# Stick-breaking heads in pairs: scores in two row tiles, values in two column tiles

## The chip, the cores and the metric

The kernel runs as one program on the eight cores of one Trainium2 chip. Each core computes 128 of the 1024 output rows and reads all weights itself; no data passes between cores. The metric is the device time of the slowest core, in microseconds (us). Engines are called as in the profile: PE (TensorE), DVE (VectorE), ACT (ScalarE), POOL (GpSimd) and SP (which here only issues transfers). Each has its own instruction queue and they meet at semaphores.

## What is computed

A decoder layer. `h = rms_norm(x) * (1 + scale1) + shift1` is projected; eight stick-breaking heads of 64 and four latent heads (128 plus 64 rotary) attend; both outputs are normed, mixed and projected, and a SwiGLU block follows. The change touches the stick-breaking heads:

```python
z = jnp.einsum('bthd,bshd->bhts', q[:, q0:kend], k[:, :kend]).astype(jnp.float32) * scale
log_beta = jax.nn.log_sigmoid(z)
log_1m = jnp.where(strict, jax.nn.log_sigmoid(-z), 0.0)
after = lax.cumsum(log_1m, axis=3, reverse=True) - log_1m
w = jnp.where(strict, jnp.exp(log_beta + after), 0.0)
outs.append(jnp.einsum('bhts,bshd->bthd', w.astype(v.dtype), v[:, :kend]))
...
mixed = jnp.concatenate([rms_norm(o_sb, out_norm_sb[l]), rms_norm(o_mla, out_norm_mla[l])], axis=-1)
```

A core's keys lie in reversed order, so that the running product over later keys is one scan from left to right.

## The kernel before, in words

Almost every product is made of three float32r matmuls, high by high, low by high and high by low (helper `three`, lines 1370 to 1372); ACT makes the high part and DVE the low part of each operand. The stages on PE, in order: modulation and keys (to about 105 us), values and queries (to 150 us), the latent pass (to 182 us: the projection to the 320 latent columns `low`, key tiles 0 to 3 and then 4 to 7, each over eight chunks `kt`), the stick-breaking heads with "side" work between them (to 263 us), the latent heads' softmax, context and output projection (to 311 us), the SwiGLU block.

A stick-breaking head `u` goes through a fixed chain over four engines:

- PE `stick_scores(u)`: two banks of 512 keys; for each the mask by identity matmuls (lines 1509, 1510, 1512) and three matmuls with the queries `QPH`/`QPL` as weights. A head has 64 dimensions; the other 64 partitions of its query tile are zero (POOL fills them, line 490), so a matmul spans 128 partitions.
- ACT `stick_omb(u)` and `stick_beta(u)`: sigmoid of minus and plus the scores (lines 663, 668).
- DVE `stick_scan(u)`: the running product (line 1126); `stick_product(u)`: times beta (line 1132).
- PE `stick_turn(u)`: eight transposes to banks 4 and 5 (line 1366); ACT `stick_copy(u)`: to `wT` (line 685).
- PE `stick_values(u)`: eight float32 matmuls with `wT` as weights, 64 columns of `VS` moving (line 1633), into bank 6.

Side items (`SIDE_SLOTS`) are the small steps of the latent heads: `qup` query up-projection, `ckT` transposed latents, `kv` key up-projection, `g` and `gs` the gate rows of the modulation, `qTn`, `qTr`, `krT` transposed queries and rotary keys. All use bank 7, so item n waits until ACT (`side_a`) and, where there is a low part or a gate, DVE (`side_v`) have read item n-1:

```python
                pe.wait_ge(sem["side_a"], side_a_count(SIDE[n - 1]))
                pe.wait_ge(sem["side_v"], side_v_count(SIDE[n - 1]))
```

The order of each engine's work is written out by hand; nothing is reordered. The stick output `o_sb` has queries in partitions; ACT squares it with a running sum (line 810), and four transposes (`mix_turn`) turn it for the output projection.

In the program's listing a matmul `ps<-a,b` has `b` as weights and `a` moving where `a` is the wider; 32x256 after it is rows by columns of the output.

Of the kernel before, what the change touches and what calls it, by code (L numbers as in the profile page):

```python
# [17 lines left out]
P = 128  # L18
# [27 lines left out]
EARLY_SLOT = [0, 1, 2, 3, 0, 2, 4, 3, 0, 2, 4, 0, 4, 0]  # L46
# [19 lines left out]
GATE_PIECES = [(172, 176, 180, 184), (112, 124, 116, 140), (124, 140, 128, 144), (128, 144, 132, 148)]  # L66
# [5 lines left out]
LOW_BANK = [2, 3, 4, 5, 0, 1, 6, 7]  # L72
# [8 lines left out]
SIDE_SLOTS = [[("qup", 0), ("qup", 1), ("ckT", 0)], [("ckT", 1), ("g", 0), ("gs", 0)], [("ckT", 2), ("ckT", 3), ("g", 1), ("gs", 1)], [("kv", 0), ("kv", 1), ("kv", 2)],  # L81
              [("kv", 3), ("kv", 4), ("kv", 5), ("g", 2), ("gs", 2)], [("kv", 6), ("kv", 7), ("qTn", 0)], [("qTr", 0), ("krT", 0), ("g", 3), ("gs", 3)], [("krT", 1)]]
SIDE = [item for slot in SIDE_SLOTS for item in slot]
# [45 lines left out]
def build(nc, io):  # L129
# [40 lines left out]
    raw_kb = [12, 28, 44, 188, 156]  # L170
    raw = [at(f"raw{s}", [P, CHUNK], F32, kb) for s, kb in enumerate(raw_kb)]
    WL = [at(f"WL{s}", [P, CHUNK], F32R, kb) for s, kb in enumerate(raw_kb)]
    WH = [at(f"WH{s}", [P, CHUNK], F32R, kb + 8) for s, kb in enumerate(raw_kb)]
# [25 lines left out]
    QPH = [at(f"QPH{e}", [P, SBH // 2, P], F32R, kb) for e, kb in enumerate((161, 169))]  # L199
    QPL = [at(f"QPL{e}", [P, SBH // 2, P], F32R, kb) for e, kb in enumerate((18, 25))]  # L200
# [68 lines left out]
    def stick_at(u):  # L269

        return 2 * ((u + 1) % 2)

# [5 lines left out]
    names = """cols_in small_in gates_in xq_in consts left_one q_zero qr_zero pow_done ms_done silu_done x_sq sq_add_a sq_add_b ssq_mm diag_done bc_mm bc_copied xr_done  # L278
# [10 lines left out]
    w_in = [ctx.enter_context(nc.semaphore(f"w_in{k}")) for k in range(5)]  # L289
# [35 lines left out]
    def stick_bank(u):  # L325
        return pair(stick_at(u))
# [13 lines left out]
    def _(sp):  # L340
# [21 lines left out]
        def load_early(i):  # L362
            name, n = EARLY_CHUNKS[i]
            s = EARLY_SLOT[i]
            before = [k for k in range(i) if EARLY_SLOT[k] == s]
            if before:
                sp.wait_ge(*early_used(before[-1]))
            elif s == 4:

                sp.wait_ge(sem["ada2_acc"], N_ADA2)  # L370
            sp.dma_start(raw[s][:, 0:width(i)], io["w_" + name][n]).then_inc(w_in[s], 16)
# [50 lines left out]

        def load_late(j):
# [3 lines left out]
            elif s == 0:  # L427
                sp.wait_ge(*early_used(I_UK))
                sp.wait_ge(sem["s_qk"], SBH)
# [27 lines left out]
    def _(pool):  # L457
# [28 lines left out]
        pool.wait_ge(sem["q_mm"], 1)  # L486
        for e in range(2):
            o = slice(SBD * (1 - e), SBD * (2 - e))
            for k, q in enumerate((QPH[e], QPL[e])):
                G.memset(q[o, :, :].bitcast(F32), 0.0).then_inc(sem["q_zero"], 1)  # L490

                pool.wait_ge(sem["q_zero"], 2 * e + k + 1)
# [60 lines left out]
    def _(act):  # L553
# [96 lines left out]
        act.wait_ge(sem["q_zero"], 4)  # L650
        for e in range(2):
            o = slice(SBD * e, SBD * (e + 1))
            A(QPH[e][o, :, :], four(ps[o, 6, :]), ACT.Copy).then_inc(sem["qp_h"], 1)
        split(10)
        act.wait_ge(sem["turn_mm"], 2)
        for kt in range(3):
            A(cqT[0][:, kt, :], ps[:, 7, kt * P:(kt + 1) * P], ACT.Copy, scale=cols[:, C_QA + kt:C_QA + kt + 1]).then_inc(sem["cqT_h"], 1)

        def stick_omb(u):
            act.wait_ge(sem["s_qk"], u + 1)  # L660
# [1234 lines left out]
```

## Time and profile before

| | |
|---|---|
| runs | 414.08, 416.2, 444.3 us; median 416.2 |
| profiled execution | 416.29 us, of which the slowest core's span is 414.5 us |
| spans of the cores | 407.7, 414.0, 414.5, 411.6, 413.3, 410.4, 409.3, 408.5 us |
| busy on core 2 | PE 375.4, PE weight load 305.7, DVE 277.8, ACT 205.1, POOL 44.8 us |
| chain that ended last | PE 79%, DVE 7%, ACT 5%, issue 5%, DMA 2% |

Core 2 is the slowest and the one the rows come from where no other is named. A span runs from a core's first to its last instruction; the rest of a run's time lies around it. Busy time of PE is the union of its matmuls, whose modelled ends overlap the next one's start: what a group costs is read from start to start. "Issue" is idle time that the profile gives to no releaser.

### The profile page before, as it was taken

The numbers are of one execution on the slowest core, as the hardware profiler recorded it, in microseconds if no ns is written. First come the engines' busy times: TensorE is split into PE (matmuls) and PEld (weight loads), VectorE is DVE, ScalarE is ACT, GpSimd is POOL, SyncE is SP. The second block draws the span as 40 slices with busy tenths as digits, with TensorE's granted clock in tenths as the row PEclk, the third lists the DMA queues.
The fourth block names the chain that finished last, engine by engine and source line by source line (L and its number), as shares of the span: only waits on it lengthen the run. The fifth ranks groups of instructions, "written<-read, shape, count | busy, mean of one in ns | idle before, by whom it ended". The sixth has DMA issues, their size and how long they took to land.

```text
span 414.5 us, 5267 instructions; the slowest of 8 cores (407.7 to 414.5 us)
## 1 busy us (share of the span) xinstructions
PE 375.4 (91%) x2099; PEld 305.7 (74%) x2099; DVE 277.8 (67%) x305; ACT 205.1 (49%) x256; POOL 44.8 (11%) x45
## 2 busy tenths in 40 slices
PE   0779989999999999996899877999988999999995
PEld 0546767888888999984668563979966888888884
DVE  0462685979963324449678782466778999888973
ACT  3320524442051323456546562767668777787850
POOL 1000000000000020013670910210000000000000
PEclk9969998999999989999999995999999999999999
DMA  6999902877640772017263336004399999999951
GB/s 171 348 334 315 346 27 83 272 244 200 205 179 0 219 257 102 9 50 219 87 185 120 103 114 190 2 0 154 110 297 347 344 348 341 349 344 344 321 205 51
DMA packets 16456, 82.19 MB, mean 198 GB/s; under 512 B 2096, under 2 KB 2224, under 8 KB 10032
## 3 DMA queue, kind: packets, MB, share of 16 engines
q1 hardware_dynamic: 16432, 81.86, 60.4%
q8 instruction: 17, 0.28, 0.3%
q14 instruction: 7, 0.06, 0.1%
HBM read 81.33 MB, written 0.52 MB: 197 GB/s over the span
## 4 chain that ended last, share of the span: by engine, by line
PE 79%; DVE 7%; ACT 5%; issue 5%; DMA 2%; SPq 1%; POOL 0%; POOLq 0%; DVEq 0%; ACTq 0%
PE ps L1370 19%; PE ps L1372 19%; PE ps L1371 19%; PE ps L1366 5%; PE ps L1378 3%; PE ps L1501 3%; PE ps L1633 3%; PE ps L1601 2%; DMA x_in<-xT 2%; PE ps L1603 1%; PE ps L1407 1%; DVE left L1126 1%; DVE sq_sum L952 1%; PE ps L1487 1%; DVE x_in L939 1%
## 5 line engine op out<-in xcount | busy, mean ns | idle before, releaser
L882 DVE TENSOR_TENSOR dL<-draw,dH 128x2048 fp32r<-128x2048 f32 x36 | 81.1, 2288 | 9.7 <-ACT dH L570 9.7
L570 ACT ACTIVATE dH<-draw 128x2048 fp32r<-128x2048 f32 x36 | 67.4, 1915 | 6.7 <-DMA draw<-down 4.8
L1370 PE MATMUL ps<-WH,hH 128*128 128x512 f32 (+1 forms) x128 | 45.2, 354 | 0.0
L1371 PE MATMUL ps<-WL,hH 128*128 128x512 f32 (+1 forms) x128 | 44.9, 351 | 0.0
L1372 PE MATMUL ps<-WH,hL 128*128 128x512 f32 (+1 forms) x128 | 44.9, 351 | 0.0
L1370 PE MATMUL ps<-dH,h2H 128*128 128x512 f32 x88 | 35.4, 402 | 1.3 <-DVE h2L L1331 1.3
L1372 PE MATMUL ps<-dH,h2L 128*128 128x512 f32 x88 | 34.5, 392 | 0.0
L1371 PE MATMUL ps<-dL,h2H 128*128 128x512 f32 x88 | 34.3, 390 | 0.0
L878 DVE TENSOR_TENSOR WL<-raw,WH 128x2048 fp32r<-128x2048 f32 (+4 forms) x13 | 24.1, 1857 | 12.7 <-ACT WH L560 12.7
L597 ACT ACTIVATE hH<-x_in,mod 128x512 fp32r<-128x512 f32 x16 | 11.5, 723 | 41.9 <-DVE x_in L939 41.9
L480 POOL TENSOR_TENSOR rms<-ms,nhalf 128x1 f32<-128x1 f32 (+3 forms) x12 | 16.6, 1387 | 139.0 <-DVE ms L894 132.6
L560 ACT ACTIVATE WH<-raw 128x2048 fp32r<-128x2048 f32 (+4 forms) x14 | 21.3, 1528 | 11.7 <-DMA raw<-w_q 5.8
L1370 PE MATMUL ps<-hH,WH 128*128 128x512 f32 x64 | 26.8, 418 | 0.0
L1370 PEld LDWEIGHTS ps<-WH,hH 128*128 128x128 f32 x128 | 24.3, 190 | 2.6
L1371 PEld LDWEIGHTS ps<-WL,hH 128*128 128x128 f32 x128 | 24.3, 190 | 2.5
L1372 PEld LDWEIGHTS ps<-WH,hL 128*128 128x128 f32 x128 | 24.2, 189 | 2.5
L1372 PE MATMUL ps<-hH,WL 128*128 128x512 f32 x64 | 25.8, 403 | 0.0
L1371 PE MATMUL ps<-hL,WH 128*128 128x512 f32 x64 | 25.7, 401 | 0.0
L1378 PE MATMUL ps<-mask_own,identb 128*128 128x256 bf16 x84 | 13.9, 340 | 12.7 <-ACT sq L585 12.7
L1126 DVE TENSOR_TENSOR_SCAN left<-omb 128x1023 f32<-128x1023 f32 x8 | 19.9, 2483 | 6.4 <-ACT omb L663 6.4
L1378 PEld LDWEIGHTS ps<-mask_own,identb 128*128 128x128 bf16 x84 | 10.1, 123 | 15.6 <-issue 12.7
L1370 PEld LDWEIGHTS ps<-dH,h2H 128*128 128x128 f32 x88 | 16.5, 188 | 5.0 <-DVE dL L882 1.9
(269 smaller groups left out, 819.9 us busy)
## 6 DMA issues: line engine op xcount, KB each, us to landing
draw<-gu SPq DMA_DIRECT2D x22, 1024.0 KB, 12.1
draw<-down SPq DMA_DIRECT2D x11, 1024.0 KB, 14.1
ada<-ada SPq DMA_DIRECT2D x8, 1024.0 KB, 12.7
ada<-ada SPq DMA_DIRECT2D x16, 512.0 KB, 5.7
gate_w<-ada_g SPq DMA_DIRECT2D x16, 512.0 KB, 6.5
x_in<-xT SPq DMA_DIRECT2D x8, 512.0 KB, 10.4
draw<-wout SPq DMA_DIRECT2D x4, 1024.0 KB, 8.7
raw<-w_q SPq DMA_DIRECT2D x4, 896.0 KB, 6.4
```

What stands on the lines that cost most here:

```text
L480: G.tensor_tensor(rms[:, row, at0:at0 + n], ms[:, row, at0:at0 + n], nhalf[:, 0:n], ALU.pow).then_inc(sem["pow_done"], 1)
L560: A(WH[s][:, 0:width(i)], raw[s][:, 0:width(i)], ACT.Copy).then_inc(sem["w_h"], 1)
L570: A(late_high(j)[:], draw[j % NR][:], ACT.Copy).then_inc(sem["d_h"], 1)
L878: V.tensor_tensor(WL[s][:, 0:width(i)], raw[s][:, 0:width(i)], WH[s][:, 0:width(i)], ALU.subtract).then_inc(sem["w_l"], 1)
L882: V.tensor_tensor(dL[j % NR][:], draw[j % NR][:], late_high(j)[:], ALU.subtract).then_inc(sem["d_l"], 1)
L1126: V.tensor_tensor_scan(l[:, 1:S], x[:, 0:S - 1], x[:, 0:S - 1], 1.0, ALU.mult, ALU.bypass).then_inc(sem["s_scan"], 1)
L1366: return nc.tensor.transpose(out, src, ident[:])
L1370: mm(out, lhs[0], rhs[0], start=first, stop=False, skip_group_check=shared)
L1371: mm(out, lhs[0], rhs[1], start=False, stop=False, skip_group_check=shared)
L1372: return mm(out, lhs[1], rhs[0], start=False, stop=last, skip_group_check=shared)
L1378: mm(ps[:, bank, 0:2 * P], identb[:], mask_own[:].rearrange("p k n -> p (k n)"), start=True, stop=True)
L1501: last = mm(ps[:, b, 0:c.stop - c.start], l, w[:, kt % 2, c], start=(kt == 0 and k == 0), stop=(kt == KD - 1 and k == 2))
```

## The change

Two heads are handled at once. The queries are no longer zero-padded: `QPH` and `QPL` hold head 2i in partitions 0 to 63 and head 2i+1 in 64 to 127, and each score matmul uses one half (a row tile), the two heads alternating and writing to different banks. All four score banks of a pair are masked first. The values are turned: `VS` (64 columns) is the weight, `wT` (128 columns) moves, and the two heads write to partitions 0 to 63 and 64 to 127 of bank 6 (column tiles). The output is therefore already turned: `mix_turn(o_sb)` goes, and the sum of its squares is now taken by four matmuls with a column of ones. The first pair's scores stand in the latent pass after `kt` 2 (before, head 0's after `kt` 1), and head 0's transposes stand behind the pass instead of in it. Side items, gate transfers and their buffers, and latent banks are dealt out anew; the last query chunk has a raw buffer of its own.

```diff
-LOW_BANK = [2, 3, 4, 5, 0, 1, 6, 7]
+LOW_BANK = [4, 5, 2, 3, 4, 5, 6, 7]
...
-SIDE_SLOTS = [[("qup", 0), ("qup", 1), ("ckT", 0)], [("ckT", 1), ("g", 0), ("gs", 0)], [("ckT", 2), ("ckT", 3), ("g", 1), ("gs", 1)], [("kv", 0), ("kv", 1), ("kv", 2)],
-              [("kv", 3), ("kv", 4), ("kv", 5), ("g", 2), ("gs", 2)], [("kv", 6), ("kv", 7), ("qTn", 0)], [("qTr", 0), ("krT", 0), ("g", 3), ("gs", 3)], [("krT", 1)]]
+SIDE_SLOTS = [[[("qup", 0)], [("qup", 1), ("ckT", 0)], [("ckT", 1), ("g", 0), ("gs", 0), ("ckT", 2), ("ckT", 3)]],
+              [[("kv", 0)], [("kv", 1)], [("kv", 2), ("g", 1), ("gs", 1), ("kv", 3)]],
+              [[("kv", 4)], [("kv", 5)], [("kv", 6), ("g", 2), ("gs", 2), ("kv", 7), ("qTn", 0)]],
+              [[("qTr", 0)], [("krT", 0)], [("krT", 1), ("g", 3), ("gs", 3)]]]
...
@@ DVE, behind the latent pass @@
         stick_scan(0)
         stick_product(0)
         low_means(0)
+        stick_scan(1)
+        stick_product(1)
         latents_normed(0)
         low_squares()
         split(11)
...
+        low_sums()
+        low_means(1)
+        for i in range(SBH // 2 - 1):
+            stick_scan(2 * i + 2)
+            sides(SIDE_SLOTS[i][0])
+            stick_product(2 * i + 2)
+            stick_scan(2 * i + 3)
+            if i == 0:
+                latent_query_means()
+            sides(SIDE_SLOTS[i][1])
+            stick_product(2 * i + 3)
+            if i == 0:
                 latents_normed(1)
...
@@ PE @@
+            for e in range(2):
+                for hf in range(2):
+                    mask(2 * e + hf, hf, M_STRICT)
             for hf in range(2):
                 c = slice(BANK * hf, BANK * (hf + 1))
-                mask(b + hf, hf, M_STRICT)
-                last = three(ps[:, b + hf, :], (QPH[u % 2][:, u // 2, :], QPL[u % 2][:, u // 2, :]), (KH[:, u // 2, c], KL[:, u // 2, c]), False, True, shared=True)
+                for n, (q, k) in enumerate(((QPH, KH), (QPH, KL), (QPL, KH))):
+                    for e in range(2):
+                        o = slice(SBD * e, SBD * (e + 1))
+                        last = mm(ps[:, 2 * e + hf, :], q[o, i, :], k[o, i, c], start=False, stop=(n == 2), skip_group_check=True)
...
-                last = mm(ps[:, 6, u * SBD:(u + 1) * SBD], wT[u % 2][:, k * P:(k + 1) * P], VS[:, k, u * SBD:(u + 1) * SBD], start=(k == 0), stop=(k == NT - 1), skip_group_check=True)
+                for e in range(2):
+                    u = 2 * i + e
+                    last = mm(ps[SBD * e:SBD * (e + 1), 6, i * P:(i + 1) * P], VS[:, k, u * SBD:(u + 1) * SBD], wT[e][:, k * P:(k + 1) * P], start=(k == 0), stop=(k == NT - 1),
+                              skip_group_check=True)
...
+        for i in range(SBH // 2 - 1):
+            stick_scores(i + 1)
+            stick_turn(2 * i)
+            sides(SIDE_SLOTS[i][0])
+            stick_turn(2 * i + 1)
+            sides(SIDE_SLOTS[i][1])
+            stick_values(i)
+            sides(SIDE_SLOTS[i][2])
+        stick_turn(SBH - 2)
+        side("qTr", 0)
+        stick_turn(SBH - 1)
+        side("krT", 0)
+        key_turn(0)
+        stick_values(SBH // 2 - 1)
+        side("krT", 1)
+        key_turn(1)
+        side("g", 3)
         scores(0)
-        stick_values(SBH - 1)
+        side("gs", 3)
         key_turn(2)
...
-        mix_turn(o_sb)
+        pe.wait_ge(sem["o_sq"], 1)
+        for c in range(4):
+            last = mm(ps[:, 6, 0:1], junk[0][:, c * P:(c + 1) * P], ones[:, 0:1], start=(c == 0), stop=(c == 3))
+        last.then_inc(sem["mix_mm"], 1)
```

ACT follows the same order (`stick_omb`, `stick_copy`, side copies, `stick_beta`, twice a round), with both heads of pair 0 ahead of its squares of the latents.

How the PE queue stands in the middle of the stage, before: one head's scores, then a side item, the previous head's transposes and the values of the head before it (`QPH_137` is the tile of the odd heads).

```order
L1509 MATMUL ps<-mask_own,identb 128x128
L1510 MATMUL ps<-mask_past,identb 128x384
L1370 MATMUL ps<-KH,QPH_137 128x512
L1371 MATMUL ps<-KL,QPH_137 128x512
L1372 MATMUL ps<-KH,QPL_139 128x512
L1512 MATMUL ps<-mask_past,identb 128x512
...
L1366 MATMUL ps<-ident,low 128x128 x4
L1366 MATMUL ps<-ident,beta_142 128x128 x8
L1633 MATMUL ps<-VS,wT_146 128x64 x8
```

The same place in the changed program, pair 2's scores and pair 1's turns and values:

```order
L1492 MATMUL ps<-mask_own,identb 128x128
L1493 MATMUL ps<-mask_past,identb 128x384
L1495 MATMUL ps<-mask_past,identb 128x512
...
L1514 MATMUL ps<-KH,QPH 128x512 x2
L1514 MATMUL ps<-KL,QPH 128x512 x2
L1514 MATMUL ps<-KH,QPL 128x512 x2
...
L1349 MATMUL ps<-ident,beta_143 128x128 x8
...
L1349 MATMUL ps<-ident,beta_144 128x128 x8
...
L1620 MATMUL ps<-wT_146,VS 64x128
L1620 MATMUL ps<-wT_147,VS 64x128
```

The two heads' matmuls now alternate, and a pair has as many score and twice as many value instructions as one step of before had for one head.

The DVE queue behind the latent pass, before, from head 0's product to the low part of the first transposed latent (`ckTL`), for which the next side item on PE waits:

```order
L1132 TENSOR_TENSOR beta_142<-beta_142,left 128x1024
L1109 TENSOR_SCALAR ms<-ssx 128x4
L894 TENSOR_SCALAR ms<-ssx 128x4
L1117 TENSOR_TENSOR low<-low,rms 128x4x256
L1096 TENSOR_TENSOR low_sq_153<-low 128x1280
L878 TENSOR_TENSOR WL_82<-raw_77,WH_87 128x1152
L1102 TENSOR_REDUCE ssx<-low_sq_153 128x4 x2
L1109 TENSOR_SCALAR ms<-ssx 128x4
L894 TENSOR_SCALAR ms<-ssx 128x4
L1126 SCALAR_TENSOR_TENSOR left<-omb_141 128x1023
L1132 TENSOR_TENSOR beta_143<-beta_143,left 128x1024
L1153 SCALAR_TENSOR_TENSOR ckTL<-ps,cols,ckTH 128x512
```

The same in the changed program, from head 1's scan on (the first row):

```order
L1112 SCALAR_TENSOR_TENSOR left<-omb_142 128x1023
L1118 TENSOR_TENSOR beta_144<-beta_144,left 128x1024
...
L866 TENSOR_TENSOR WL_83<-raw_77,WH_89 128x1152
L1088 TENSOR_REDUCE ssx<-low_sq_154 128x4 x2
...
L1112 SCALAR_TENSOR_TENSOR left<-omb_141 128x1023
L1118 TENSOR_TENSOR beta_143<-beta_143,left 128x1024
L1112 SCALAR_TENSOR_TENSOR left<-omb_142 128x1023
L1166 TENSOR_REDUCE ssx<-qsq 128x4
L882 TENSOR_SCALAR ms<-ssx 128x4
L1141 SCALAR_TENSOR_TENSOR ckTL<-ps,cols,ckTH 128x512
```

Between the split of the query weights (`WL_83`, line 878 before) and `ckTL` there stood one scan and one product; now there are two scans, one product and the sums of the latent queries. Head 1's scan and product have moved ahead of that split.

## Rows read from the trace of the kernel before

**Rows 1.** Busy time by stretch of core 2; PEclk is the granted clock.

```profile
172.00:205.00 33.00, 28.99 (x194) 24.15 (x193) 21.93 (x23) 19.55 (x39) 10.23 (x7) 1.00 0.38 114
...
245.00:265.00 20.00, 15.72 (x91) 11.10 (x91) 8.53 (x9) 9.40 (x13) 0.00 (x0) 0.74 0.51 153
```

**Rows 2.** PE timeline (start, us, what): one head's scores, turns, values.

```profile
200.26 0.22 PE L1509 MATMUL ps<-mask_own,identb 128*128 128x128 bf16 x1
...
200.94 0.40 PE L1372 MATMUL ps<-KH,QPL 128*128 128x512 f32 x1
201.18 0.39 PE L1512 MATMUL ps<-mask_past,identb 128*128 128x512 bf16 x1
...
202.10 0.60 PE L1366 MATMUL ps<-ident,low 128*128 128x128 f32 x4
202.54 1.04 PE L1366 MATMUL ps<-ident,beta 128*128 128x128 f32 x8
203.41 1.90 PE L1633 MATMUL ps<-VS,wT 128*128 128x64 f32 x16
205.15 0.61 PE L1366 MATMUL ps<-ident,low 128*128 128x128 f32 x4
```

**Rows 3.** PE timeline around gate item g0, in four column tiles of 32.

```profile
195.66 1.92 PE L1601 MATMUL ps<-gate_w,silu_c 128*32 128x512 f32 x16 [1.74 <-issue]
197.51 2.00 PE L1633 MATMUL ps<-VS,wT 128*128 128x64 f32 x16
```

**Rows 4.** PE timeline of the latent pass: chunk 7 of the first half; scores of head 0.

```profile
163.41 0.39 PE L1370 MATMUL ps<-WH,hH 128*128 128x320 f32 x1
...
168.77 0.23 PE L1509 MATMUL ps<-mask_own,identb 128*128 128x128 bf16 x1
```

**Rows 5.** ACT timeline: first sigmoid of head 0, first and last of 16 square rows.

```profile
170.81 1.02 ACT L663 ACTIVATE omb<-ps 128x1024 f32<-128x1024 f32 x1 [6.24 <-PE ps L1372]
...
172.64 0.41 ACT L678 ACTIVATE junk<-low 128x256 f32<-128x256 f32 x1
...
176.59 0.19 ACT L678 ACTIVATION_READ_ACCUMULATOR junk<-low 128x1 f32 x1
```

**Rows 6.** DVE timeline from 165 us.

```profile
165.39 1.68 DVE L1089 COPY low<-ps 128x320 f32<-128x320 f32 x4
...
183.46 1.49 DVE L1096 TENSOR_TENSOR low_sq<-low 128x1280 f32<-128x1280 f32 x1 [3.29 <-ACT low L695]
184.87 1.35 DVE L878 TENSOR_TENSOR WL<-raw,WH 128x1152 fp32r<-128x1152 f32 x1
186.14 1.55 DVE L1102 TENSOR_REDUCE ssx<-low_sq 128x4 f32<-128x1024 f32 x2
...
188.03 2.29 DVE L1126 TENSOR_TENSOR_SCAN left<-omb 128x1023 f32<-128x1023 f32 x1
190.43 1.23 DVE L1132 TENSOR_TENSOR beta<-beta,left 128x1024 f32<-128x1024 f32 x1
```

**Rows 7.** Core 2 from 245 us: timeline of PE and of DVE.

```profile
245.90 1.90 PE L1633 MATMUL ps<-VS,wT 128*128 128x64 f32 x16
250.94 3.64 PE L1601 MATMUL ps<-gate_w,silu_c 128*32 128x512 f32 x16 [3.15 <-issue]
...
263.46 0.22 PE L1509 MATMUL ps<-mask_own,identb 128*128 128x128 bf16 x1
...
250.15 0.69 DVE L1163 TENSOR_TENSOR KRL<-ps,KRH 128x512 fp32r<-128x512 f32 x1
```

**Rows 8.** PE by stretch: busy, granted clock, DMA share, GB/s.

```profile
250.00:251.00 1.00, 0.06 (x4) 0.50 0.82 205
...
260.00:261.00 1.00, 1.00 (x10) 0.88 0.11 25
```

**Rows 9.** The item after g3 on core 0 (PE timeline).

```profile
252.92 1.12 PE L1603 MATMUL ps<-g_row,per_group 128*128 128x512 f32 x2 [0.71 <-ACT g_row L716]
```

**Rows 10.** The page, part 6: a gate piece (KB each, median us from issue to landing).

```profile
gate_w<-ada_g SPq DMA_DIRECT2D x16, 512.0 KB, 6.5
```

More of the change, by code:

```diff
@@ L288, in build @@
     gate_w_in = [ctx.enter_context(nc.semaphore(f"gate_w_in{n}")) for n in range(2)]
-    w_in = [ctx.enter_context(nc.semaphore(f"w_in{k}")) for k in range(5)]
+    w_in = [ctx.enter_context(nc.semaphore(f"w_in{k}")) for k in range(6)]
     d_in = [ctx.enter_context(nc.semaphore(f"d_in{k}")) for k in range(NR)]
@@ L325, in stick_bank @@
     def stick_bank(u):
-        return pair(stick_at(u))
+        return pair(2 * (u % 2))
     def context_at(n):
@@ L649, in _ @@
         act.wait_ge(sem["turn_mm"], 1)
[L650 to L653, printed above, removed]
+        A(QPH[:], four(ps[:, 6, :]), ACT.Copy).then_inc(sem["qp_h"], 1)
         split(10)
@@ L758, in context_high, with sides @@
             A(ctxH[:, d, 2 * P * hp:2 * P * (hp + 1)], context_at(n), ACT.Copy, scale=cols[:, C_KVA + d:C_KVA + d + 1]).then_inc(sem["ctx_h"], 1)
-        for u in range(SBH):
-            first, rest = SIDE_SLOTS[u][:1], SIDE_SLOTS[u][1:]
-            ahead = u in (2, 6)
-            if ahead:
-                side(*first[0])
-            if u < SBH - 1:
-                stick_omb(u + 1)
-            else:
-                stick_copy(u)
-            if not ahead:
-                side(*first[0])
-            if u < SBH - 1:
-                stick_beta(u + 1)
-            for item in first:
-                squares_of(*item)
-            if u == 0:
-                side(*rest[0])
-                side(*rest[1])
-                squares_of(*rest[0])
-            elif u == 2:
-                side(*rest[0])
-                stick_copy(u)
-                for item in rest[1:]:
-                    side(*item)
-            elif u < SBH - 1:
-                stick_copy(u)
-                for item in rest:
-                    side(*item)
-                    squares_of(*item)
-            if u == 1:
+        def sides(items):
+            for item in items:
+                side(*item)
+                squares_of(*item)
@@ L1073, in _ @@
         mean_square(CQ_ROW, 0, ssx[:, SS_CQ:SS_CQ + 1], 1, QR)
-        dve.wait_ge(sem["qp_h"], 2)
-        for e in range(2):
-            o = slice(SBD * e, SBD * (e + 1))
-            V.tensor_tensor(QPL[e][o, :, :], four(ps[o, 6, :]), QPH[e][o, :, :], ALU.subtract).then_inc(sem["qp_l"], 1)
+        dve.wait_ge(sem["qp_h"], 1)
+        V.tensor_tensor(QPL[:], four(ps[:, 6, :]), QPH[:], ALU.subtract).then_inc(sem["qp_l"], 1)
         powered()
@@ new lines, in sides @@
+        def sides(items):
+            for item in items:
+                side(*item)
+                key_sums(*item)
+        low_sums()
[9 more added lines that the diff above has]
+            stick_product(2 * i + 3)
+            if i == 0:
+                latents_normed(1)
+            elif i == 1:
@@ L1239, in key_low @@
+        side("krT", 0)
         def key_low(h):
@@ L1264, in _ @@
         key_low(0)
-        for item in SIDE_SLOTS[SBH - 1]:
-            side(*item)
+        side("krT", 1)
         key_low(1)
         maxima(0)
+        side("gs", 3)
         key_low(2)
```

214 lines of the change are left out of this document (94 added, 120 removed).

## The prediction

> **What bounds the kernel now.** I read the busy times by stretch first, then PE's timeline through the stage, then DVE's and ACT's for what PE waits on, then the clock. [rows 1] show a stage in which PE works 29.0 of 33 us and 15.7 of 20: PE sets the pace and yet stands still, and in the last stretch the granted clock is 0.74. [rows 2] give one step of the stage: a head's scores from 200.26 to 202.10 (1.84 us), its eight transposes 0.87, its values 1.74. [rows 7] show how PE waits there. It ends head 5's values at 247.80 and stands until 250.94; the row says "issue", but the gate item needs the low part of the rotary keys (`side_v`), which DVE begins at 250.15 and ends at 250.84, behind a scan and a product. In that stop the clock falls to 0.50 and is back only in the 261st us [rows 8]: the gate item takes 3.64 us where g0 took 1.92 [rows 3]. So this stage obeys two bounds, PE's work and the turn of bank 7 through ACT and DVE, and a long stop is paid twice. What follows the first latent scores at 263.46 is nearly all PE, and its weight transfers wait for PE's progress, so a shift there reaches the end whole.
>
> **The change, part by part.** All times are core 2's, at full clock until the clock's own term.
>
> *Scores.* A 512-column matmul follows the last by 0.24 us (200.94 to 201.18, [rows 2]); six are 1.41 of the 1.84, so masks are 0.43 a head. If the row tiles run side by side, a pair costs 0.86 + 6 x 0.24 = 2.3 us against 3.68; if they take turns, 0.86 + 12 x 0.24 = 3.74. No row here shows a row tile. The nearest is g0 in four column tiles [rows 3]: 16 instructions of 512 columns in 1.92 us, 0.12 each, half of what a full-width one of 512 columns costs. Column tiles do run together; I take the same of row tiles, 2.3, and 3.74 as the other end.
>
> *Values.* 16 rows take 1.74 a head, 0.11 each, with 64 columns moving and 128 of weights. Now 32 a pair move 128 columns with 64 of weights. By g0, four tiles at once cost 0.48 for 512 columns, so 128 columns cost 0.12 for all tiles together: 16 x 0.12 = 1.9 us a pair, or 16 x 0.11 = 1.75 at the present spacing; in turns 3.5, as now. I take 1.75.
>
> *Switches.* In one mode the next row starts 0.17 before the modelled end (203.41 against 203.58, [rows 2]); behind g0's column tiles only 0.07 before it (197.51 against 197.58, [rows 3]). A switch loses 0.1 us. The Trainium skill, "TensorEngine Tiling (Array Packing)", Key Properties, says that changing the tiling mode drains TensorE; the trace agrees, and by a full drain the sum would hold more of this than I put. Four switches a pair are 16; ten fall where PE waits anyway, six cost 0.6 together. Ends: 0 and 3 us (16 x 0.19, a matmul's whole overlap).
>
> *Latent pass.* Thirty-six matmuls lie between 163.41 and 168.77 [rows 4]: 0.149 each, 1.79 a chunk. The second half began at 165.2 into a free bank; now key tile 4 takes the bank of tile 0, which DVE has copied at 165.8 (1.68/4 each, [rows 6]). PE waits 0.65. Scores of pair 0: 165.85 + 3 x 1.79 = 171.2, to 173.5. The pass ends at 173.5 + 5 x 1.79 = 182.45, pair 1's scores at 184.75, head 0's transposes at 185.6, `qup` 0 (9 matmuls between 0.15 and 0.24) at 187.2, head 1's transposes at 188.1.
>
> *ACT and DVE behind it.* ACT starts 0.2 after the scores: four sigmoids at 0.915 (170.81 to 172.64 for two, [rows 5]) to 177.35, squares of the latents 4.14 to 181.5. DVE has head 0's product at 178.3 and then **waits for those squares**, since `low_means(0)` stands ahead of head 1's scan. From 181.5 it has, in order: means 0.4, scan 2.4, product 1.2, norm 1.2, squares 1.4, split 1.3 (that is 189.4, and `qup` 1 waits for it, 1.3 us of PE), sums and means 1.9, scan 2.4, product 1.2, scan 2.4, query sums about 1.1 (768 elements against 1024 and more in 1.55), `ckTL` 0.7: 17.6 us, to 199.1 [rows 6]. PE does `qup` 1, `ckT` 0 and the values of pair 0 to 193.9 and then needs that `ckTL` for `ckT` 1. **It stops for 5.2 us.** Before, DVE had it at 192.4 (190.43 + 1.23 + 0.7). Then `ckT` 1, g0, gs0, `ckT` 2 and 3 are 4.1 us of work and four passages through ACT and DVE at about 1.4: pair 2's scores start at 208.8.
>
> *Two rounds.* PE work of a round: scores 2.3, turns 1.75, four `kv` of six matmuls 5.6, values 1.75, gate 2.8: 14.2. Waits: values for the odd head's copy, behind five ACT steps, 1.8; g for a copy 0.8; gs for `g_row` 0.7; the last `kv` for DVE, with the latent queries ahead, 1.8: 19.3. Round 2 has a transpose more and no queries: 19.55. The end, two turns, three small transposes, two key turns, values and g3, is 8.5 of work and 3.0 of waits. First latent scores: 208.8 + 19.3 + 19.55 + 11.5 = 259.15, against 263.46.
>
> *Clock.* Before, PE stopped at 247.80, the clock was low by 250.5 and for ten us. A longer stop at 193.9 should do the same: low from about 197 to 207. In it lie g0 (+1.85) and part of gs0 (+0.35): +2.2. Ends: 0.4, as on core 0, where the next gate item was at full speed two us after g3 [rows 9], and 5, if pair 2's scores and turns are still in it.
>
> *The rest.* The zero fills on POOL and half of ACT's and DVE's query split go, beside a PE that is not waiting: 0. Between the first latent scores and the context head 7's values (1.74) make way for gs3 (0.93), but the second transposes then wait longer for the same key splits: 0. The sum of squares in eight rows of 0.11 for four transposes: +0.5, less 0.4 because the mix no longer waits on PE: +0.1. g3's four pieces start together 10.9 us before use; a piece lands in 6.5 [rows 10], so nothing if four of them need no more than 4 us beyond that; each us beyond is a us of PE. The output weights' transfers start behind them, and their first use comes after the whole softmax.
>
> Sum: 259.15 + 2.2 + 0.6 - 263.46 + 0.1 = -1.4. The profiled execution is 416.29, 0.1 above the median of the runs: **414.9 us**, no measurable change. The pairs take 12.5 us off PE (4 x 1.4 and 4 x 1.73) and end the old stop; the new stop, its clock and the rounds' waits take back nearly all.
>
> **Rivals.**
> - *No half clock* (or a stop under 3 us). For it: stops of 1.7 us left the clock alone [rows 3]. Against: the stop reckoned is longer than the one that dropped it. 414.9 - 2.2 = 412.7.
> - *Row tiles take turns*, so the pairing of scores does nothing. Only g0's column tiles speak against it. Pair 0's scores push the squares and all behind by 1.44, pair 1's hide behind the wait of `qup` 1, pairs 2 and 3 are on PE's path: +4.3, **419.2, slower than before**. The sign turns once two alternated matmuls take over 0.24 + 1.4/18 = 0.32 us.
> - *The half clock lasts* through the thinly filled stretch into pair 2: +3 to +5, 418 to 420.
> - *PE bound.* If DVE is not late, for it runs side items sooner than I string them, PE's 12.5 us come off and nothing returns: 403.8. For it speaks PE's 88% in [rows 1], against it the list on DVE, which is fixed in order.
>
> **How the numbers follow.** Forecast 0.43, no half clock 0.18, turns 0.14, lasting half clock 0.10, PE bound 0.12, others 0.03. The range 410 to 420.5 takes in all but PE bound, and turns with a lasting half clock together (0.03), and some of the small terms. Faster by over 2% (under 408; 2% is about what a measurement of this kernel can tell from no change) is PE bound and a little of a stop that is absent altogether: 0.14. Slower by over 2% (over 424.6) needs two of the bad cases: 0.05. Within: 0.81.
>
> **What would show it.** Right: alternated score rows 0.12 apart; PE standing some 5 us before the second `ckT` transposes, ahead of it a DVE without gaps from the means on; half clock behind it, and none at g3; first latent scores 1 to 2 us earlier. Wrong: score rows 0.24 apart; a much shorter stop there; first latent scores before 255 or after 266 us; g3 waiting for DMA.

## The result, and the profile after

The changed kernel takes **422.2 us** (median of 4 runs, 420.8 to 423.0) against 415.4 for the kernel before on the same chip (the median of its four): ratio **1.016, interval 1.011 to 1.022**. The forecast was 414.9, with 410 to 420.5 as its range. The kernel became slower where I forecast no change, and the time lies outside the range.

The profiled execution took 422.57 us. Its cores are not alike:

```profile
core 0: 409.9 us, clock 0.977
...
core 3: 419.1 us, clock 0.957
core 4: 410.4 us, clock 0.977
...
core 6: 420.6 us, clock 0.954
```

Cores 2, 3, 5 and 6 lie between 418 and 421 us, the others between 410 and 414. The slowest of eight sets the time.

PE timeline of core 6, the slowest: two score rows of pair 0, values of pair 0, the stop, gate item g0 and the items behind it, up to pair 2.

```profile
171.91 0.50 PE L1514 MATMUL ps<-KH,QPH 64*128 64x512 f32 x2
172.24 0.39 PE L1514 MATMUL ps<-KL,QPH 64*128 64x512 f32 x2
172.47 0.40 PE L1514 MATMUL ps<-KH,QPL 64*128 64x512 f32 x2
...
200.16 1.09 PE L1349 MATMUL ps<-ident,low 128*128 128x128 f32 x4 [5.67 <-issue]
203.51 3.64 PE L1586 MATMUL ps<-gate_w,silu_c 128*32 128x512 f32 x16 [2.26 <-issue]
207.86 2.07 PE L1588 MATMUL ps<-g_row,per_group 128*128 128x512 f32 x2 [0.71 <-ACT g_row L709]
210.76 1.09 PE L1349 MATMUL ps<-ident,low 128*128 128x128 f32 x4 [0.83 <-issue]
213.46 1.09 PE L1349 MATMUL ps<-ident,low 128*128 128x128 f32 x4 [1.61 <-ACT ckTH L698]
214.34 0.31 PE L1492 MATMUL ps<-mask_own,identb 128*128 128x128 bf16 x1
...
218.74 1.10 PE L1349 MATMUL ps<-ident,beta 128*128 128x128 f32 x8
...
266.63 1.92 PE L1586 MATMUL ps<-gate_w,silu_c 128*32 128x512 f32 x16 [0.64 <-issue]
```

Two score matmuls of 512 columns, one in each row tile, now take 0.23 us together, about as long as one took in [rows 2] (0.24). So the row tiles run side by side. (A pair has twelve such matmuls, twice as many as one head had before, and they run in six steps of two.) The old stop ahead of the last gate item [rows 7] is gone (0.64). The new one is where it was forecast, ahead of the second `ckT` transposes: 5.67 us. Behind it everything runs at half speed, up to and into the scores of pair 2, which take 4.4 us (214.34 to 218.74) where those of pair 1 took 2.56. The windows show for how long (core 6, then core 0; the PEclk column is the third from the right):

```profile
196.00:200.00 4.00, 0.00 (x0) 0.00 (x0) 3.96 (x5) 0.00 (x0) 3.90 (x2) 0.73 0.99 304
...
204.00:208.00 4.00, 3.29 (x17) 0.59 (x9) 0.00 (x0) 0.60 (x1) 3.84 (x5) 0.50 0.00 0
...
212.00:216.00 4.00, 2.54 (x10) 1.52 (x10) 1.45 (x2) 1.26 (x2) 0.00 (x0) 0.50 0.00 0
216.00:220.00 4.00, 4.00 (x23) 3.02 (x23) 0.14 (x2) 1.15 (x2) 0.00 (x0) 0.71 0.00 0
...
200.00:204.00 4.00, 3.30 (x16) 0.46 (x8) 0.00 (x0) 0.60 (x1) 3.84 (x4) 0.60 0.00 0
204.00:208.00 4.00, 1.75 (x6) 0.72 (x6) 1.34 (x2) 0.69 (x1) 2.12 (x4) 1.00 0.37 131
```

Core 6 is at half clock (1.2 instead of 2.4 GHz) from about 198 to 218 us, 20 us. Core 0, whose stop is as long and comes 4 us earlier, is back at full clock by 204, after some 10 us. Cores 1, 4 and 7 do as core 0 does, cores 2, 3 and 5 as core 6. That parts their times in this stage by 3.7 to 4.0 us. The spans differ by more, because the cores also reach the stage at different moments (158.9 to 163.0 us) and take 148.0 to 151.2 us behind it.

**The measure used below.** Cores start at different moments, so I measure on each core from its transposes of the normed latent queries (`ident,cqn`) to its first rotary matmul of the latent scores (moving `KRH`, 0.9 us behind the first mask). I call it *the stage*. The part from there to the first context matmul is 17.5 us in every core at full clock (17.3 before), so what the stage gains or loses is passed on.

| kernel | stage, us, by core |
|---|---|
| before | 98.4 to 103.0, six cores 100.0 to 101.2 |
| changed | 103.0 on cores 0, 1, 4, 7; 106.7 to 107.0 on 2, 3, 5, 6 |
| forecast of the changed one | 99.7 |

In e5 to e13 some or all cores ran at a mean granted clock of 0.93 or less in every run, of the kernel before too, so those are read from the cores or dies whose clock stayed over 0.95, or, where none did, against the kernel before on the same chip.

### The profile page after: what moved, and what is told of

Read it like the earlier page. It is cut to its first block, busy times and chain, and to the rows that moved or that the text cites. A ratio compares the mean times of both kernels' runs of the same rounds, so it can differ in the third digit from the quotient of the medians.

```text
span 420.6 us, 5268 instructions; the slowest of 8 cores (409.9 to 420.6 us)
## 1 busy us (share of the span) xinstructions
PE 370.0 (88%) x2103; PEld 295.0 (70%) x2103; DVE 274.6 (65%) x304; ACT 205.1 (49%) x254; POOL 46.7 (11%) x41
## 4 chain that ended last, share of the span: by engine, by line
PE 76%; ACT 7%; issue 7%; DVE 7%; DMA 2%; SPq 1%; POOL 0%; POOLq 0%; DVEq 0%; ACTq 0%
PE ps L1353 18%; PE ps L1355 18%; PE ps L1354 18%; PE ps L1349 4%; PE ps L1484 3%; PE ps L1586 2%; PE ps L1361 2%; PE ps L1620 2%; DMA x_in<-xT 2%; PE ps L1514 2%; PE ps L1390 1%; PE ps L1470 1%; PE ps L1588 1%; DVE sq_sum L940 1%; DVE x_in L927 1%
## 5 line engine op out<-in xcount | busy, mean ns | idle before, releaser
L483 POOL TENSOR_TENSOR rms<-ms,nhalf 128x1 f32<-128x1 f32 (+3 forms) x12 | 20.6, 1713 | 227.5 <-DVE ms L882 219.5
L866 DVE TENSOR_TENSOR WL<-raw,WH 128x2048 fp32r<-128x2048 f32 (+4 forms) x13 | 24.1, 1857 | 11.7 <-ACT WH L556 11.5
L593 ACT ACTIVATE hH<-x_in,mod 128x512 fp32r<-128x512 f32 x16 | 11.5, 723 | 39.4 <-DVE x_in L927 39.4
L1112 DVE TENSOR_TENSOR_SCAN left<-omb 128x1023 f32<-128x1023 f32 x8 | 18.3, 2289 | 12.3 <-ACT omb L656 11.9
L1361 PE MATMUL ps<-mask_own,identb 128*128 128x256 bf16 x84 | 11.9, 307 | 12.6 <-ACT sq L581 12.6
L1361 PEld LDWEIGHTS ps<-mask_own,identb 128*128 128x128 bf16 x84 | 9.1, 111 | 14.6 <-issue 12.6
```

Source lines behind the costliest of these rows:

```text
L483: G.tensor_tensor(rms[:, row, at0:at0 + n], ms[:, row, at0:at0 + n], nhalf[:, 0:n], ALU.pow).then_inc(sem["pow_done"], 1)
L866: V.tensor_tensor(WL[s][:, 0:width(i)], raw[s][:, 0:width(i)], WH[s][:, 0:width(i)], ALU.subtract).then_inc(sem["w_l"], 1)
L1112: V.tensor_tensor_scan(l[:, 1:S], x[:, 0:S - 1], x[:, 0:S - 1], 1.0, ALU.mult, ALU.bypass).then_inc(sem["s_scan"], 1)
L1361: mm(ps[:, bank, 0:2 * P], identb[:], mask_own[:].rearrange("p k n -> p (k n)"), start=True, stop=True)
```

## The experiments

**1 and 2. The half clock.** Spare matmuls into a free bank, whose results nobody reads: e1 in the stop, e4 (second diff) ahead of the items behind it. Each moves 256 columns of a mask past an identity and takes 0.11 us (48 in 5.41 us in e1). The expectations of e5 and e9 call them one-column matmuls; that is wrong.

```diff
             stick_values(i)
+            if i == 0:
+                warm(48, 4)
```

```diff
             stick_values(i)
-            sides(SIDE_SLOTS[i][2])
+            if i == 0:
+                for n, item in zip((0, 10, 3, 4, 7), SIDE_SLOTS[0][2]):
+                    warm(n, 4)
+                    side(*item)
+            else:
+                sides(SIDE_SLOTS[i][2])
```

> The changed kernel with 48 idle matmuls (256 columns, 5.3 us at full clock) behind the values of pair 0, into banks 4 and 5 that nobody needs then; they fill the stop of 5.67 us and delay nothing. Theory 1 (the stop costs by the clock it drops): the granted clock stays at 1.0 behind it, g0 takes 1.92 instead of 3.64 us, pair 2's scores 2.6 instead of 4.4, and the cores that were slow lose 5.7 us: 416.5 us. Theory 2 (the stop itself and the rounds' waits on ACT and DVE are the loss, the clock a side effect that the waits hide): under 2 us gained, 420.5 or more.

> The changed kernel with its stop as it is and 24 idle matmuls in the waits behind it, up to pair 2's scores (10 ahead of g0, 3 ahead of gs0, 4 and 7 ahead of the last two transposed latents). Theory 1a (the half clock lasted 19 us on four cores because the stretch behind the stop holds little PE work): full clock is back before pair 2's scores on all cores, 3 to 4 us gained: 418.5 us. Theory 1b (its length is a matter of the core and not of the work in it): cores 2, 3, 5 and 6 stay at half into pair 2, and the filling at half clock costs up to 1 us: 422 to 423 us.

Measured: e1 1.0077 (1.0044 to 1.0111), 419.5 us, between its two theories. Its profile shows a stage of 101.3 us on cores 1 and 5, where no half clock came, and up to 102.95 on the other six, where the clock fell at g0 for some 3 us (g0 waited 2.72). But that profile is of an execution of 416.4 us; in six of the ten runs one or two cores had a mean granted clock of 0.965 to 0.967 and a span of 416.8 to 418 us, which points to a longer half clock there. e4 1.0024 (1.0002 to 1.0046), 416.9 us, better than its theory 1a (418.5); stage 101.35 to 102.15 on all cores. Core 6 of e4:

```profile
196.00:200.00 4.00, 0.00 (x0) 0.00 (x0) 3.97 (x3) 0.00 (x0) 4.00 (x1) 0.91 1.01 252
200.00:204.00 4.00, 3.12 (x14) 2.21 (x14) 4.00 (x5) 0.69 (x1) 3.83 (x4) 0.50 0.29 118
204.00:208.00 4.00, 3.59 (x21) 1.10 (x21) 0.13 (x1) 0.60 (x1) 3.83 (x4) 0.73 0.00 0
208.00:212.00 4.00, 2.76 (x18) 1.60 (x17) 1.44 (x2) 0.69 (x1) 2.71 (x4) 1.00 0.38 131
```

So e4 left the fall at the stop and cut its length, to some 7 us on every core: of the 6.8 us that the changed kernel stood behind the kernel before, 0.9 were left. The length of the half clock, more than its onset, was what cost.

**3. Both fills together (e5).**

> The changed kernel with both sets of spare one-column matmuls of the two runs before: 48 in the stop behind the values of pair 0 and 0, 12, 3, 4, 7 ahead of the five side steps that follow it. Theory (the clock carries most of the loss, the order of VectorE's work the rest): no core falls to half clock for more than a microsecond between the values of pair 0 and the scores of pair 2, the first latent scores start 101 to 102 us behind the transposes of the latent queries on every core, and the time is 415 to 417 us, ratio 0.998 to 1.003. Rival (the time of 48 idle matmuls and of the switches itself is what e1 and e4 still lose, the clock is only a companion): the stage stays at 102 us or more with the clock at full speed, and the time is 417.5 us or more.

Read on the six cores with a clock of 0.979 or more: stage 101.25 to 101.31 on five, 101.6 on the sixth, g0 in 1.92 us behind a wait of 1.41, granted clock 1.00 throughout the stage. The stage came out as the theory said; its time could not be tested on eight cores. Of the four dies at full clock the slowest core took 413.6 us (median), against 412.9 on two such dies of the kernel before. **At full clock the pairs take 101.3 us.** Next to the following run that is still a loss.

**4. The kernel before with its own stop filled (e3, repeated as e11 and e13).** 28 spare matmuls behind head 5's values.

```diff
                 stick_values(u - 1)
+            if u == 6:
+                warm(28, 2)
```

> The kernel before with 28 idle matmuls in its own stop ahead of g3 (3.15 us), into bank 2. Theory 1: its half clock there goes (g3 1.92 instead of 3.64 us), worth some 4.5 us on the five cores that had it for ten us: 411 us. It shows what the kernel before loses by its clock, so that with e1 the two can be compared at full clock: by the walk of the prediction the changed kernel without a half clock is not faster than this one. Theory 2 (pairing is worth its 12 us of PE once the clock is out of the way): the filled changed kernel is faster than this one.

Measured 0.9944 (0.9918 to 0.9971), 414.35 us, not the 411 of theory 1; stage 97.05 on six cores, 98.6 on two where g1 met a half clock, as it had on three cores of the kernel before. On a second chip, with all cores at a clock near 0.92, 0.991 (0.988 to 0.994). Core 2 of e3:

```profile
244.88 3.22 PE L1378 MATMUL ps<-mask_own,identb 128*128 128x256 bf16 x28
248.19 1.92 PE L1601 MATMUL ps<-gate_w,silu_c 128*32 128x512 f32 x16
```

> The kernel before with 28 spare matmuls in its stop, as in e3, again, so that the best form of either way of tiling stands on the same chip. Expected 0.992 to 0.997 of the kernel before and first latent scores at 97.0 us. If the mended pairs are better in themselves, e9 is under it by 2 us or more; if pairs only make room for an order that the kernel before could have as well, e9 and this one lie within 1 us.

So at full clock the single form takes 97.05 us and the pairs 101.3. Of the changed kernel's loss, 4.2 us is no matter of the clock.

**5. The order of VectorE's work (e2).** At pair 0 the low part of `ckT` 0 ahead of the scan of head 3, that of `ckT` 1 ahead of its product.

```diff
+            if i == 0:
+                sides(SIDE_SLOTS[0][1])
+                stick_scan(3)
+                sides(SIDE_SLOTS[0][2][:1])
+                stick_product(3)
+                latent_query_means()
```

> The changed kernel with DVE's order changed alone: the low parts of the first two transposed latents stand before and behind head 3's scan, ahead of its product, the query sums and the second norm. Theory 1 (the stop comes from DVE's written order): the stop of 5.67 us breaks into one of about 1.5 and one of about 2.6 us, the clock stays up, pair 2's scores start near 206 instead of 214.3, and the kernel takes about 414 us, near the kernel before. Theory 2 (the stop is bound by the work on DVE, whatever its order): it moves to the next side items, the clock falls there, 420 to 422 us.

Measured 1.0097 (1.0067 to 1.0128), 420.2 us. The stop moved from ahead of `ckT` 1 to ahead of g0 and was still 4.3 us. What held DVE there, on core 2, was GpSimd (DVE's rows, then POOL's):

```profile
191.66 0.74 DVE L1141 SCALAR_TENSOR_TENSOR ckTL<-ps,cols,ckTH 128x512 fp32r<-128x512 f32 x1
192.33 4.36 DVE L1112 TENSOR_TENSOR_SCAN left<-omb 128x1023 f32<-128x1023 f32 x1
196.61 0.72 DVE L1141 SCALAR_TENSOR_TENSOR ckTL<-ps,cols,ckTH 128x512 fp32r<-128x512 f32 x1
...
192.20 2.35 POOL L499 TENSOR_TENSOR WL<-raw,WH 128x1024 fp32r<-128x1024 f32 x1 [0.35 <-ACT WH L556]
```

The scan starts 0.13 us behind POOL's subtraction and takes 4.36 us instead of 2.29. POOL ends at 194.55, and 2.14 us later the scan ends, so nearly all of its work came after POOL was done. The stage was 99.8 to 99.9 us on the three cores without a long half clock, 103.6 to 103.8 on the others.

**6. GpSimd's subtraction held (e6).** The kernel as changed, with `pool.wait_ge(sem["side_mm"], SIDE_AT["g", 0] + 1)` ahead of POOL's subtraction for `w_uk`.

> The changed kernel with GpSimd's subtraction for the low part of the key weights (4.1 us from 195.3 in the changed kernel, beside VectorE's scan, reduction and means) held until TensorE has passed gate group 0. Theory (GpSimd's work slows VectorE's beside it and makes the stop longer): the two small steps of VectorE behind the scan of head 3 (0.93 and 1.28 us) become 0.8 and 0.2 us, the first transposes behind the stop start 1.0 to 1.2 us earlier against the values of pair 0 (stop 4.5 to 4.7 us), and the clock still falls to its half. Rival (the stop is VectorE's own order alone): the small steps keep their length and the stop stays at 5.5 us or more.

The two rows behind head 3's scan took 0.93 and 0.17 us, the stop 4.54, and the `ckT` 1 transposes and g0 came 1.1 and 1.5 us earlier. First DVE and POOL of the changed kernel on core 6, then the same DVE row of e6 on core 0:

```profile
198.13 1.28 DVE L882 TENSOR_SCALAR ms<-ssx 128x4 f32<-128x4 f32 x1
...
195.26 4.13 POOL L499 TENSOR_TENSOR WL<-raw,WH 128x1024 fp32r<-128x1024 f32 x1 [0.33 <-ACT WH L556]
...
195.63 0.17 DVE L883 TENSOR_SCALAR ms<-ssx 128x4 f32<-128x4 f32 x1
```

The contention was real. It was also small: the stage was 101.2 to 101.5 on cores 0, 2 and 4, and 105.3 to 105.4 on 1, 3 and 5, where the half clock lasted.

**7. Rows of one tile in turn (e8).** The three matmuls of one head, then those of the other, instead of alternating.

```diff
-                for n, (q, k) in enumerate(...):
-                    for e in range(2):
+                for e in range(2):
+                    for n, (q, k) in enumerate(...):
```

> The changed kernel with the three matmuls of one head issued before those of the other, so that neighbours use the same row tile instead of alternating. Theory (two row tiles run at the same time only when the neighbours in the queue lie in different tiles): the two times six matmuls of 512 columns of pair 1 take about 2.5 to 2.8 us instead of 1.6, the scores of a pair 3.4 to 3.8 us instead of 2.56. Rival (the order within a pair makes no difference, as the loads are taken ahead of the matmuls): 1.6 us again.

The rival held. Core 7, pair 0:

```profile
169.84 0.50 PE L1514 MATMUL ps<-KH,QPH 64*128 64x512 f32 x2
170.17 0.40 PE L1514 MATMUL ps<-KL,QPH 64*128 64x512 f32 x2
170.41 0.40 PE L1514 MATMUL ps<-KH,QPL 64*128 64x512 f32 x2
```

A half's six matmuls still show as three pairs 0.23 us apart, though in the program the second head's first one is the fourth. The theory of e8, that neighbours in the queue must lie in different tiles, was wrong.

**8. The order mended in steps (e7, e10, e9).** e7: scan and product of head 1 ahead of `low_means(0)`, `ckTL` 0 ahead of the product of head 3, query means behind it, POOL held as in e6.

```diff
         stick_product(0)
-        low_means(0)
         stick_scan(1)
         stick_product(1)
+        low_means(0)
+        low_squares()
         latents_normed(0)
-        low_squares()
```

> The changed kernel with VectorE's order around pair 0 mended: scan and product of head 1 stand ahead of the first latent means (VectorE idled 3.15 us there in the changed kernel), the low part of the first transposed latents stands ahead of the product of head 3, the query means behind that product, and GpSimd's subtraction is held as in e6. No spare matmuls. Theory (the stop and the half clock come from the order of VectorE's work, not from pairing): scan of head 2 starts near 188 us instead of 191.2, the low part of the first transposes ends near 194.6 instead of 200.1, the stop is under 1.5 us, the clock stays full up to gate group 0, first latent scores 96.5 to 98.5 us behind the transposes of the latent queries, time 410.5 to 413.5 us, ratio 0.985 to 0.994. Rival (the loss belongs to pairing: both scores of a pair must wait for both probabilities of the pair before, and the work only moves): another stop of 3 us or more opens behind gate group 0 or ahead of pair 2, and the time is 415 us or more.

Core 0 (clock 0.982):

```profile
187.97 0.66 PE L1350 MATMUL ps<-ident,low 128*128 128x128 f32 x4 [1.81 <-ACT qtok L702]
191.93 0.63 PE L1350 MATMUL ps<-ident,low 128*128 128x128 f32 x4 [1.40 <-issue]
195.92 3.64 PE L1587 MATMUL ps<-gate_w,silu_c 128*32 128x512 f32 x16 [3.37 <-issue]
```

The long stop was gone, split into three, and in the last of them (3.37 us, for `ckTL` 1 behind a product, the query means and the normed latents) the half clock came back. Stage 99.0 to 99.3 on cores 0 to 2, 103.0 on core 3: the scan of head 2 came 2.1 us earlier against the changed kernel (3.2 expected), but the 96.5 to 98.5 of its theory was missed, and "the clock stays full" was wrong.

e10 puts `ckTL` 0, the second normed latents and `ckTL` 1 ahead of the scan of head 3, and ACT's copy of `qup` 1 ahead of head 1's turned weights; e9 adds 12, 3, 4 and 7 spare matmuls ahead of g0 and the items behind it.

> The changed kernel with the order around pair 0 mended further than in e7: VectorE takes both low parts of the first transposed latents and the second half of the normed latents ahead of the scan of head 3, ScalarE copies the second part of the latent queries ahead of the turned weights of head 1, GpSimd's subtraction stays held. No spare matmuls. Theory (in e7 gate group 0 waited 3.4 us for the low part behind a product, means and the normed latents, and ran at half clock): gate group 0 starts 33 to 34.5 us behind the transposes of the latent queries (e7: 37.1), first latent scores at 94 to 96.5 us (e7: 99.1 at best), time 409 to 412 us, ratio 0.980 to 0.990. Rival (less idle time still lets the clock fall, for longer): gate group 0 runs in 3.6 us instead of 1.9 on most cores, first latent scores 97 us or later on some core, time 412.5 us or more.

> As e10, with 12 spare one-column matmuls ahead of gate group 0 and 3, 4 and 7 ahead of the three steps behind it. Theory (spare matmuls keep the clock at full speed in waits that stay): gate group 0 in 1.9 us on every core, first latent scores 94 to 96 us behind the transposes of the latent queries with a spread of under 1 us between the cores, time 409 to 411.5 us, ratio 0.980 to 0.988, not slower than e10. Rival (the waits are short enough without them): same time as e10 within 0.5 us.

On a chip with every core near 0.92: e10 0.995 (0.992 to 0.999), e9 0.990 (0.986 to 0.994). g0 came at 33.4 us at best, as expected, but the stage was 99.0 to 99.8 in e10 and 97.4 to 100.05 in e9, not 94 to 96.5, and the single form beside it (e11) had 97.05 to 99.1 and a time 0.5 us lower. By the terms set for e11, pairs had shown no gain of their own so far. What was won ahead of g0 went again behind it (core 6; DVE, POOL, PE):

```profile
204.07 3.35 DVE L1125 TENSOR_TENSOR beta<-beta,left 128x1024 f32<-128x1024 f32 x1
...
208.40 0.69 DVE L1151 TENSOR_TENSOR gates<-ps,gates 128x512 f32<-128x512 f32 x1
...
203.99 2.35 POOL L500 TENSOR_TENSOR WL<-raw,WH 128x1024 fp32r<-128x1024 f32 x1 [5.49 <-PE ps L1597]
...
209.19 0.63 PE L1360 MATMUL ps<-ident,low 128*128 128x128 f32 x4 [3.13 <-issue]
```

I had let POOL go at g0, and it met the next product; the gate sum's addition came 2.7 us later than it does in e12 below.

**9. POOL let go behind the gate sums (e12, then e14 for a time).** e9 with `SIDE_AT["gs", 0] + 1` in POOL's wait, and the gate sum's addition ahead of the query means.

> As e9, with GpSimd's subtraction released behind the gate sums of group 0 instead of behind the gate group, and VectorE adding the gate sums ahead of the query means. Theory (in e9 the step gained ahead of gate group 0 was given back behind it: the product of head 3 took 3.35 us beside GpSimd's subtraction, the gate sums' addition came 2.3 us late, and TensorE stood 3.1 us): the product takes 1.2 us, the transposes of the third latent quarter follow the gate sums 0.8 us after their end, first latent scores 94.5 to 95.5 us behind the transposes of the latent queries where the clock is full, and the ratio to the kernel before is 0.982 to 0.989. Rival (what is gained there is given back again at the next shared step, as the scores of pair 2 or the key groups wait for VectorE or ScalarE): first latent scores at 97 us or later, ratio over 0.990.

> The kernel of e12 again, for a time of all eight cores: on e12's chip the four cores with a full clock had spans of 404.6 us (median) where the kernel before had 410.8. If that holds for the whole chip, the ratio to the kernel before is 0.982 to 0.989 (408.5 to 411.5 us against 416). If the slowest of eight cores differs from a typical one, by a half clock that still falls on some core, the ratio is 0.990 or more.

Core 4 of e12, one of the four at full clock:

```profile
194.76 1.92 PE L1598 MATMUL ps<-gate_w,silu_c 128*32 128x512 f32 x16 [0.40 <-issue]
197.39 1.12 PE L1600 MATMUL ps<-g_row,per_group 128*128 128x512 f32 x2 [0.27 <-ACT g_row L710]
199.34 0.63 PE L1361 MATMUL ps<-ident,low 128*128 128x128 f32 x4 [0.39 <-issue]
```

Stage 94.25 to 94.34 us on cores 4 to 7, and the slowest core of a die at full clock took 407.6 us (median of 10 runs) against 413.0 for the kernel before (9). The single form, with its own stop filled, beside it:

> The kernel before with 28 spare matmuls in its stop, as in e3, on the chip of e12. Expected 0.990 to 0.997 of the kernel before; first latent scores 97.0 us behind the transposes of the latent queries where the clock is full. If the order was all that the pairs lacked, e12 is under this by 1.5 to 3 us; if pairs gain nothing of their own, the two lie within 1 us.

Its slowest core of such a die took 409.8 us (median of 8); its stage was 97.05 on one core and 98.5 to 98.7 on three with a short half clock. So at full clock the mended pairs take 2.8 us less in the stage than the single form with its stop filled, and the dies stand 2.2 us apart, within the 1.5 to 3 us set for e13. e14 then gave **410.96 us, 0.988 (0.9855 to 0.991)** on all eight cores, inside its range of 0.982 to 0.989; stage 94.3 on seven cores and 96.2 on core 5, where a half clock of some 3 us came. That is faster than the kernel before, by 1.2%. The single form's 0.994 (e3) is from another measurement.

One rival stands untested. The pairs of e12 have a mended order on three engines; the single form has its old order and only its stop filled. Its g3 still waits those 3 us for DVE (the 28 spare matmuls of 3.22 us above stand there), and no run moved that. So the 2.8 us are not shown to be the worth of pairing alone.

## Why the prediction failed

Offsets from each core's `ident,cqn` transposes; the forecast's on the same scale; e5 is the changed kernel at full clock.

| us from `cqn` | forecast, full clock | e5, core 0 | changed, core 6 |
|---|---|---|---|
| scores of pair 0 | 8.0 | 8.2 | 8.2 |
| scores of pair 1 | 19.3 | 19.7 | 19.7 |
| `ckT` 1 transposes (end of the stop) | 35.9 | 37.45 | 37.4 |
| scores of pair 2 | 45.6 | 48.1 | 51.6 |
| scores of pair 3 | 64.9 | 67.5 | 72.9 |
| head 6's transposes | 84.5 | 88.3 | 93.7 |
| first mask of the latent scores | 96.0 | 100.35 | 105.75 |

With its 0.6 for switches and 2.2 for the clock the forecast stood at 98.8, against 105.75. It is 6.95 short: 3.2 by the clock and 3.75 by the rest (4.35 between the first two columns, less the 0.6 for switches). Either error alone would have left the time near 418 to 419 us, inside the range; it took both to leave it. The clock's term is the largest single miss.

**Clock: the step that failed.** The mechanism was named, the stop that sets it off was at its place, and the ends held "5, if pair 2's scores and turns are still in it". I put it at 2.2, from a fall of ten us [rows 8]. On core 6 it cost 105.75 - 100.35 = **5.4 us**: g0 3.64 instead of 1.92, its sums 2.07 instead of 1.12, two sets of transposes 0.45 more each, the scores of pair 2 1.85 more: 5.4. On core 0 it cost 1.7. I priced one typical core, and with eight cores the slowest sets the time. I had put the lasting fall at 0.10 as a rival; it was the case on four cores of eight, and the 418 to 420 I gave it were low by the terms below. Its rival "no half clock" leaned on stops of 1.7 us that left the clock alone. That is so on core 2; on cores 0, 5 and 6 of the same profile g1 took 3.4 to 3.6 us, at half clock, behind a wait of 1.65.

**ACT and DVE behind it: 1.5 short at the stop, 1.0 behind it.** The list of DVE's work, without a gap from the means on, was right to 0.4 us up to the end of head 3's scan (197.2 on core 6). Then POOL's subtraction and the means met: 1.28 us for a row that takes 0.17. POOL was nowhere in the list, though [rows 1] show it with 10.2 us of work in that stretch. e6 put that at 1.1 us. Of the 1.0 behind the stop, 0.9 is g0's own wait: 2.26 us where a passage was put at 1.4, since `ckTL` 1 stood behind a product and the normed latents.

**Two rounds: 1.4 short.** Round 1 took 19.4 (put: 19.3). Round 2 took 20.8 instead of 19.55. PE's rows of core 6: values of round 1, values of round 2, and the end of round 2.

```profile
225.33 1.97 PE L1620 MATMUL ps<-wT,VS 128*64 128x128 f32 x32 [1.76 <-ACT wT L678]
...
244.79 1.97 PE L1620 MATMUL ps<-wT,VS 128*64 128x128 f32 x32 [1.76 <-ACT wT L678]
...
255.95 0.66 PE L1349 MATMUL ps<-ident,qtok 128*128 128x128 f32 x4 [0.69 <-ACT kn L711]
256.44 1.04 PE L1349 MATMUL ps<-ident,beta 128*128 128x128 f32 x8
```

The other waits of the two rounds are also equal (gate 0.69, its sums 0.72, the last `kv` 0.83). What round 2 has more is the item of the transposed queries with its wait, some 1.3 us; I had put it, net, at 0.25. In the same round DVE met POOL once more:

```profile
242.95 3.95 DVE L1118 TENSOR_TENSOR beta<-beta,left 128x1024 f32<-128x1024 f32 x1 [0.23 <-ACT beta L661]
...
242.22 3.61 POOL L538 TENSOR_TENSOR kn<-kn,rms 128x2048 f32<-128x2048 f32 x1
```

POOL ends at 245.83 and the product, of 1.23 us, at 246.90. This one cost PE nothing: head 6's transposes, which need that product, start at 256.44, right behind the row ahead of them. The end of the stage took 12.0 instead of 11.5; no run says why.

**Right.** *Scores*: six alternated pairs of matmuls at 0.23; a pair 2.56 with its switches (put: 2.3 and 0.2). *Values*: 1.9 a pair, the upper of the two readings (225.33 to 227.23, put 1.75). *Switches*: 0.1 each (183.08 + 0.21 to 183.39, 184.65 + 0.23 to 184.98). The Trainium skill, "TensorEngine Tiling (Array Packing)", Key Properties, says that changing the tiling mode drains TensorE; a change cost no more than this 0.1 us here. *Latent pass*: within 0.4. *The rest*: g3 did not wait for its pieces, and the part up to the first context matmul grew by 0.3 (put: 0.1). The whole part behind the stage was 1.1 us longer on the slowest core than on the slowest before (151.2 against 150.1); both have a wait of 1.9 us ahead of the output projection, and what makes the difference is open. *Rivals*: "row tiles take turns" and "PE bound" did not occur, nor did "no half clock".

**What the error in judgement was.** I took the new stop as the price of pairing. e12 shows that it was the price of an order: with the work of DVE, ACT and POOL reordered around pair 0, the stage takes 94.3 us where it took 101.3 at full clock (e5). Of the 5.4 us that e12's dies gained on the kernel before, 3.2 come to the single form too, with its stop filled (e13).

## What to carry to other kernels

When a change makes PE faster than the engines that feed it, write down those engines' lists again up to the next shared item, GpSimd's with them, and move what PE needs first to the front; here that was worth 7.0 us of the stage (e5 to e12). Price a stop by its worst core: if PE is thinly used behind it, the half clock can last, and here two dozen spare matmuls ahead of the thin items cost less than the fall (e4). Keep GpSimd's two-input work away from VectorE's scans and products on the path, by a wait on an event that comes when VectorE is idle.

## What the hardware showed

- **A half clock can outlast its stop by far where PE is thinly used.** After the same stop it lasted some 10 us on core 0 and 20 on core 6 of the same run, and each had three others like it; with 24 spare matmuls behind the stop (e4) it lasted some 7 us and was over before pair 2 on all. Thin use alone does not hold it: on core 0 it ended with the same thin work behind it.
- **In these rows VectorE and GpSimd did not share, the later one waited.** Three cases above: 2.29 to 4.36 us (e2), 1.23 to 3.35 (e9), 1.23 to 3.95 (changed), each ending about one normal duration (less 0.15 us) behind POOL's end. The Trainium skill, "SBUF — State Buffer", Who interferes with whom, says that a VectorE instruction with two inputs in SBUF contends with a GpSimd instruction that reads SBUF, over a shared port pair that is locked exclusively. The rows agree, for the scan as well.
- **Row tiles of 64 run two 512-column float32r matmuls in 0.23 us**, also where the program gives one head's three first (e8). The Trainium skill, "TensorE: Matmul & The Clock Gate", What overlaps and what doesn't (Part 3), has matmuls start and end strictly in program order. e8's records show the second head's first matmul beside the first head's first, so here page and measurement differ, and the measurement decides. One run shows it, by recorded starts, and the pace of 0.23 a pair bears it out.
- Not settled: why the fall lasted twice as long on some cores as on others with the same program.
